# Attention in two halves, a residual from tokens on chip, and small loads on another queue

## The edit

Attention is done for four key heads (u = 0, 1) at a time, with a step of its own for scores, for the normalization ("probs"), for the transposes and for the product with the values, in groups 2, 3 and 4. The first residual, alpha times x, is multiplied out of the transposed tokens that already lie in SBUF (`x_own`) against alpha times the identity, where before it was a load (`x_res`) against that matrix. Four matrices of 128 x 128 (identity, ones, a triangle, alpha times the identity) are made by GpSimd and no longer part of the loaded constants. The loads of the rows, the constants, the own tokens and the features are started by ScalarE, and SyncE begins with the ring.

```diff
@@ -88,9 +88,9 @@
 WIDE_TILES = [KT] * 6 + [2 * KT, KT] + [KT] * 6 + [KT_H + 1]
 
 
-K_ID, K_ONES, K_AFTER, K_PAST, K_WIN, K_QSUM = 0, 128, 256, 384, 512, 640
-K_SEL, K_KEYS, K_TRI, K_CAUSAL, K_DIAG, K_VALID, K_ALPHA = 768, 896, 1024, 1056, 1120, 1152, 1154
-K_WIDTH = 1282
+K_PAST, K_WIN, K_QSUM, K_SEL, K_KEYS = 0, 128, 256, 384, 512
+K_TRI, K_CAUSAL, K_DIAG, K_VALID = 640, 672, 736, 768
+K_WIDTH = 770
 
 F_CONV = 0
 F_BIAS = F_CONV + SSD_GROUPS * FEATS * CONV_TAPS
...
@@ -160,9 +160,11 @@
     extra[SSD_GROUPS, 1].append(("y_norm", (1,), 0))
     extra[SSD_GROUPS, 2].append(("y_turn", (1,), 1))
     extra[2, 0].append(("q_turn", (), 1))
-    extra[2, 3].append(("scores", (), 2))
-    extra[3, 0].append(("p_turn", (), 2))
-    extra[3, 3].append(("attend", (), 2))
+    for u in range(2):
+        extra[2 + u, 1].append(("scores", (u,), 1))
+        extra[2 + u, 2].append(("probs", (u,), 0))
+        extra[2 + u, 4].append(("p_turn", (u,), 1))
+        extra[3 + u, 0].append(("attend", (u,), 1))
 
     for g in range(SSD_GROUPS):
         for f in range(FEATS):
...
@@ -222,13 +224,16 @@
         x_hl = sbuf("x_hl", KT, 2, SEQ, dtype=F32R)
         mixer_end = place[0]
         x_own = sbuf("x_own", KT, REACH + OWN)
-        x_res = sbuf("x_res", QUAD_W)
         weights_place = list(place)
         w_hi = sbuf("w_hi", 2, HALF, dtype=F32R)
         w_lo = sbuf("w_lo", 2, HALF, dtype=F32R)
         x_raw = sbuf("x_raw", 2, KT // 2, SEQ, at=weights_place)
         assert weights_place[0] <= place[0]
         cst = sbuf("cst", K_WIDTH)
+        ident = sbuf("ident", P)
+        ones = sbuf("ones", P)
+        after = sbuf("after", P)
+        alpha_eye = sbuf("alpha_eye", P)
         feat = sbuf("feat", F_WIDTH)
         rows = sbuf("rows", R_SMALL)
         small = sbuf("small", R_SMALL)
...
@@ -375,10 +379,6 @@
         @block.sync
         def _(sp_eng):
-            sp_eng.dma_start(cst[:], a["consts"]).then_inc(consts_landed, 16)
-            sp_eng.dma_start(rows[0:QUADS], a["rows"]).then_inc(consts_landed, 16)
-            sp_eng.dma_start(feat[:], a["feat"]).then_inc(consts_landed, 16)
-
             def source(kind, details):
                 if kind == "dt":
                     return a["w_dt"]
...
@@ -412,8 +411,6 @@
                 if (kind,) + details == ("wide", W_PA, 0):
 
                     sp_eng.dma_start(ln_rows[0:QUADS], a["ln_rows"]).then_inc(consts_landed, 16)
-                if c == RING:
-                    sp_eng.dma_start(x_res[:], a["x_res"]).then_inc(consts_landed, 16)
             for n in range(2):
                 cols = slice(QUAD_W // 2 * n, QUAD_W // 2 * (n + 1))
                 sp_eng.wait_ge(ln_out, 2 + n)
...
@@ -423,8 +420,17 @@
         @block.gpsimd
         def _(pool):
+            nc.gpsimd.memset(ones[:], 1.0).then_inc(pool_step, 1)
+            nc.gpsimd.memset(alpha_eye[:], ALPHA).then_inc(pool_step, 1)
             nc.gpsimd.memset(kz[:], 0.0).then_inc(kz_zeroed, 1)
             nc.gpsimd.memset(sqrt_warm[:], 1.0).then_inc(warm_set, 1)
+            pool.wait_ge(pool_step, 2)
+            nc.gpsimd.affine_select(ident[:], ones[:], [[-1, P]], ALU.is_equal, 0.0, base=0, channel_multiplier=1
+                                    ).then_inc(consts_made, 1)
+            nc.gpsimd.affine_select(after[:], ones[:], [[-1, P]], ALU.is_gt, 0.0, base=0, channel_multiplier=1
+                                    ).then_inc(consts_made, 1)
+            nc.gpsimd.affine_select(alpha_eye[:], alpha_eye[:], [[-1, P]], ALU.is_equal, 0.0, base=0, channel_multiplier=1
+                                    ).then_inc(consts_made, 1)
 
 
         @block.tensor
...
@@ -461,8 +467,8 @@
                 if k == 0 and w >= 2:
                     wait_wide_taken(pe, w - 2)
                 if w == W_PB and k == 0:
-                    wait_turn_taken(pe, turn_of["attend",] + 1)
-                    wait_turn_taken(pe, turn_of["attend",])
+                    for u in range(2):
+                        wait_turn_taken(pe, turn_of["attend", u])
                 if w == W_PA and k % KT == 0:
                     wait_turn_taken(pe, turn_of["y_turn", k // KT])
                 if w == W_O and k == 0:
...
@@ -472,13 +478,15 @@
                 if w == W_DOWN and k == 0:
                     for r in range(len(HIDDEN_ROUNDS)):
                         wait_turn_taken(pe, turn_of["h_turn", r])
-                residual = {W_O: x_res, W_DOWN: x1}.get(w)
-                if k == 0 and residual is not None:
-
-                    if w == W_O:
-                        pe.wait_ge(consts_landed, 96)
+                residual = w in (W_O, W_DOWN)
+                if k == 0 and w == W_O:
                     for j in range(QUADS):
-                        pe.matmul(wide(w)[OWN * j:OWN * j + OWN, :], cst[:, K_ALPHA + OWN * j:K_ALPHA + OWN * (j + 1)], residual[:],
+                        for b in range(QUADS):
+                            pe.matmul(wide(w)[OWN * j:OWN * j + OWN, P * b:P * b + P], x_own[:, QUADS * j + b, REACH:REACH + OWN],
+                                      alpha_eye[:], start=b == 0, stop=False, skip_group_check=True)
+                elif k == 0 and w == W_DOWN:
+                    for j in range(QUADS):
+                        pe.matmul(wide(w)[OWN * j:OWN * j + OWN, :], alpha_eye[:, OWN * j:OWN * (j + 1)], x1[:],
                                   start=True, stop=False)
                 n = HIDDEN_ROUNDS[(w - W_GU) // 2] if W_GU <= w < W_DOWN else QUAD_W
                 first = 0
...
@@ -489,7 +497,7 @@
                 weights = chunk_here(c)
                 for j in range(QUADS):
                     mm = pe.matmul(wide(w)[OWN * j:OWN * j + OWN, first:first + n], stationary(w, k), weights[:, n * j:n * j + n],
-                                   start=k == 0 and residual is None, stop=last)
+                                   start=k == 0 and not residual, stop=last, skip_group_check=w == W_O)
                 mm.then_inc(chunk_used, 1)
 
             def split_half(m, *chunk):
...
@@ -552,10 +560,11 @@
                     split_products(y_ps, SSD_HEADS, "dt")
                 elif kind == "dt_turn":
                     pe.wait_ge(dt_summed, 1)
+                    pe.wait_ge(consts_made, 3)
                     begin_turn(t)
                     for m in range(2):
                         mm = pe.transpose(turn(t)[:, SSD_HEADS * m:SSD_HEADS * (m + 1)], proj[0:SSD_HEADS, P * m:P * (m + 1)],
-                                          cst[0:SSD_HEADS, K_ID:K_ID + SSD_HEADS])
+                                          ident[0:SSD_HEADS, 0:SSD_HEADS])
                     mm.then_inc(turn_done, 1)
                 elif kind == "kv":
                     for m in range(2):
...
@@ -626,27 +635,27 @@
                 elif kind == "scores":
                     wait_turn_taken(pe, turn_of["q_turn",])
                     wait_turn_taken(pe, turn_of["k_turn",])
-                    for u in range(2):
-                        begin_turn(t + u)
-                        for n in range(4):
-                            pair, odd = divmod(4 * u + n, 2)
-                            mm = pe.matmul(turn(t + u)[:, KEYS * n:KEYS * n + KEYS], q_t[:, pair, :], kz[:, odd, pair, :],
-                                           start=True, stop=True)
-                        mm.then_inc(turn_done, 1)
+                    u = details[0]
+                    begin_turn(t)
+                    for n in range(4):
+                        pair, odd = divmod(4 * u + n, 2)
+                        mm = pe.matmul(turn(t)[:, KEYS * n:KEYS * n + KEYS], q_t[:, pair, :], kz[:, odd, pair, :],
+                                       start=True, stop=True)
+                    mm.then_inc(turn_done, 1)
                 elif kind == "p_turn":
-                    pe.wait_ge(prob_ready, 1)
-                    for u in range(2):
-                        turn_tiles(t + u, [prob[:, 4 * u + n, :] for n in range(4)])
+                    u = details[0]
+                    pe.wait_ge(prob_ready, u + 1)
+                    turn_tiles(t, [prob[:, 4 * u + n, :] for n in range(4)])
                 elif kind == "attend":
 
-                    for u in range(2):
-                        wait_turn_taken(pe, turn_of["p_turn",] + u)
-                        begin_turn(t + u)
-                        for n in range(4):
-                            pair = (4 * u + n) // 2
-                            mm = pe.matmul(turn(t + u)[:, P * n:P * n + P], v_tm[:, P * pair:P * pair + P], prob_t[:, 4 * u + n, :],
-                                           start=True, stop=True)
-                        mm.then_inc(turn_done, 1)
+                    u = details[0]
+                    wait_turn_taken(pe, turn_of["p_turn", u])
+                    begin_turn(t)
+                    for n in range(4):
+                        pair = (4 * u + n) // 2
```

(95 more changed lines are left out.)

## The program it belongs to

```python
def token_mixer(x, ...):
    z, xbc, dt, q, k, v, ga, gb = split(x @ w_in)
    y_ssd = ssd_branch(z, xbc, dt)                          # 64 heads in 8 groups
    y_att = sliding_window_sink_attention(q, k, v, sinks)   # 32 query heads, 8 key heads, 128 keys
    merged = sigmoid(ga) * (y_ssd @ w_pa) + sigmoid(gb) * (y_att @ w_pb)
    return merged @ w_o

def sliding_window_sink_attention(q, k, v, sinks):
    s = einsum('bclkgd,bcskd->bkgcls', q, k_band) * ATT_SCALE
    p = softmax(concatenate([where(valid, s, -inf), sink], axis=-1), axis=-1)[..., :-1]
    return einsum('bkgcls,bcskd->bclkgd', p, v_band)

x = layer_norm(alpha * x + token_mixer(x), ln1_g, ln1_b)
x = layer_norm(alpha * x + (silu(x @ w_gate) * (x @ w_up)) @ w_down, ln2_g, ln2_b)
```

## Baseline

| what | value |
|---|---|
| time, median of 3 runs | 1078.09 us (1076.67 to 1078.82) |
| span of the profiled execution, slowest core | 1064.8 us |
| spans of the 8 cores | 1059.0 to 1064.8 us |
| TensorE, matmuls | 782.0 us busy (73%) |
| VectorE | 280.3 us (26%) |
| ScalarE | 202.5 us (19%) |
| moved by the DMA engines | 353.14 MB, mean 332 GB/s |
| share of DMA in the chain that ended last | 61% |
| mean granted TensorE clock, both dies | 0.75 of full speed |

### Profiler output for the unedited kernel

The page is one execution under the profiler, slowest core; times in us unless marked ns, Lnnn a source line. Parts: engine busy times, 40 slices in busy tenths (PEclk is TensorE's granted clock), DMA queues, the critical chain, the costliest instruction groups (busy, mean ns, idle before and its releaser), DMA issues.

```text
span 1064.8 us, 10471 instructions; the slowest of 8 cores (1059.0 to 1064.8 us)
## 1 busy us (share of the span) xinstructions
PE 782.0 (73%) x4429; PEld 365.3 (34%) x4429; DVE 280.3 (26%) x476; ACT 202.5 (19%) x297; POOL 1.2 (0%) x6
## 2 busy tenths in 40 slices
PE   2777897988989999698956766656565656656665
PEld 0445575765757677576600101000000100100000
DVE  0342744547456655464500001000000000000001
ACT  2232523334343533242300100000000000000000
POOL 0000000000000000000000000000000000000000
PEclk9999898989999999899965565555655555565556
DMA  8999999999999999999999999999999999999994
GB/s 286 340 338 335 343 337 334 343 343 303 340 314 338 343 337 327 342 343 333 341 340 341 335 342 343 335 338 342 337 343 338 341 329 344 338 333 344 339 335 169
DMA packets 50462, 353.14 MB, mean 332 GB/s; under 512 B 5608, under 2 KB 5996, under 8 KB 10860
## 3 DMA queue, kind: packets, MB, share of 16 engines
q1 hardware_dynamic: 50416, 352.48, 97.8%
HBM read 352.19 MB, written 0.26 MB: 331 GB/s over the span
## 4 chain that ended last, share of the span: by engine, by line
DMA 61%; PE 28%; DVE 6%; ACT 3%; issue 2%; SPq 1%; DVEq 0%; ACTq 0%
DMA ring_sb<-w_gu 16%; DMA ring_sb<-w_tall 11%; DMA ring_sb<-w_down 11%; PE wide_ps L491 9%; PE tall_ps L510 9%; DMA ring_sb<-w_pa 7%; DMA ring_sb<-w_gu_last 6%; PE tall_ps L512 4%; DMA ring_sb<-w_o 3%; DMA ring_sb<-w_dt 3%; DMA ring_sb<-w_down_last 2%; DMA ring_sb<-w_kv 2%; PE y_ps L617 2%; DVE conv_sb L866 2%; ACT w_hi_sb L694 2%
## 5 line engine op out<-in xcount | busy, mean ns | idle before, releaser
L491 PE MATMUL wide_ps<-ring_sb,x_t_sb 128*32 128x512 f32 (+1 forms) x768 | 165.5, 959 | 101.8 <-DMA ring_sb<-w_gu 72.9
L510 PE MATMUL tall_ps<-x_hl_sb,w_hi_sb 128*128 128x512 f32 x640 | 233.9, 405 | 8.5 <-DVE proj_sb L853 4.8
L512 PE MATMUL tall_ps<-x_hl_sb,w_lo_sb 128*128 128x256 f32 x640 | 181.4, 283 | 0.0
L969 DVE TENSOR_TENSOR w_lo_sb<-ring_sb,w_hi_sb 128x1024 fp32r<-128x1024 f32 (+1 forms) x98 | 116.9, 1214 | 216.5 <-ACT w_hi_sb L694 216.3
L510 PEld LDWEIGHTS tall_ps<-x_hl_sb,w_hi_sb 128*128 128x128 f32 x640 | 121.6, 190 | 70.4 <-issue 37.3
L694 ACT ACTIVATE w_hi_sb<-ring_sb 128x1024 fp32r<-128x1024 f32 (+1 forms) x98 | 100.7, 1045 | 158.8 <-PE tall_ps L512 78.2
L512 PEld LDWEIGHTS tall_ps<-x_hl_sb,w_lo_sb 128*128 128x128 f32 x640 | 121.6, 190 | 0.0
L491 PE MATMUL wide_ps<-ring_sb,hidden_t_sb 128*32 128x512 f32 (+1 forms) x360 | 80.3, 984 | 48.5 <-DMA ring_sb<-w_down 47.7
L491 PEld LDWEIGHTS wide_ps<-ring_sb,x_t_sb 128*32 128x32 f32 x768 | 20.1, 140 | 243.5 <-DMA ring_sb<-w_gu 164.6
L491 PE MATMUL wide_ps<-ring_sb,x_own_sb 128*32 128x512 f32 x640 | 89.6, 665 | 15.2 <-DMA ring_sb<-w_wide 15.2
L1041 DVE TENSOR_TENSOR hidden_sb<-gate_h_sb,wide_ps 128x512 f32<-128x512 f32 (+1 forms) x3 | 1.9, 643 | 270.9 <-PE wide_ps L491 270.9
(11 more groups left out here) (161 smaller groups left out, 411.3 us busy)
## 6 DMA issues: line engine op xcount, KB each, us to landing
ring_sb<-w_wide SPq DMA_DIRECT2D x80, 1024.0 KB, 17.0
ring_sb<-w_gu SPq DMA_DIRECT2D x64, 1024.0 KB, 29.1
ring_sb<-w_tall SPq DMA_DIRECT2D x48, 1024.0 KB, 16.6
ring_sb<-w_down SPq DMA_DIRECT2D x43, 1024.0 KB, 28.8
ring_sb<-w_pa SPq DMA_DIRECT2D x32, 1024.0 KB, 22.6
ring_sb<-w_gu_last SPq DMA_DIRECT2D x32, 768.0 KB, 22.8
ring_sb<-w_pb SPq DMA_DIRECT2D x16, 1024.0 KB, 18.1
ring_sb<-w_o SPq DMA_DIRECT2D x16, 1024.0 KB, 29.2
```

Source lines behind the costliest of these rows:

```text
L491: mm = pe.matmul(wide(w)[OWN * j:OWN * j + OWN, first:first + n], stationary(w, k), weights[:, n * j:n * j + n], start=k == 0 and residual ...
L510: pe.matmul(bank, hi[:, cols], x.rearrange("p o t -> p (o t)"), start=m == 0 and k == 0, stop=False, skip_group_check=True)
L512: mm = pe.matmul(bank[:, 0:SEQ], lo[:, cols], x[:, 0, :], start=False, stop=m == 1 and k == KT // 2 - 1, skip_group_check=True)
L969: V.tensor_tensor(w_lo[:, m, 0:n], ring[:, slot, cols], w_hi[:, m, 0:n].bitcast(F32), ALU.subtract).then_inc(lo_done, 1)
```

## Forecast, written ahead of the run

The prediction took the kernel to be bound by its weight stream, with TensorE keeping pace. Fewer bytes 1.5, fewer dry stretches around the attention 1.7 and an earlier ring 0.3 summed to 3.5 us, giving 1074.6 us, range 1071.8 to 1077.4.

## Timing with the edit

The kernel now needs 0.72% less time.

The kernel after takes 1066.3 us (median of 20 executions, 1063.56 to 1070.06), the kernel before 1076.72 us beside it (20 executions, 1064.82 to 1081.12). The ratio is 0.9928, 95% interval 0.9911 to 0.9944; it leaves out executions in which all cores of a die were disturbed, so it is nearer to 1 than the two medians are.

What follows compares the result with a forecast made beforehand.

Steps and rivals of the forecast that it cites:

- keeps pace: Stretch from 200 to 240 us: TensorE, busy 35.98 of 40 us, keeps up with a weight stream of 344 GB/s.
- The holes in the stream around the attention: 246-250, 254-258 and 307-312 us: the stream runs dry, losing 3.0 us together, of which 1.7 us would be saved.
- The reason given for the holes: First two holes: VectorE does all heads' softmax, steps of 1.22 us, before the next weight split; ScalarE changes tables.
- The fewer bytes: Anywhere in the stream: smaller constants and no residual load, 0.524 MB less at about 340 GB/s, 1.5 us.
- starting the ring ahead of the small loads: Order of the loads: only reorders the same bytes, given 0.3 us.
- The rival: Attention halves: ScalarE's extra table switches, 1.28 us a load, make splits late, 1080.5 us; slower by over 0.2% has 0.07.
- two dry stretches: Rival's claim: splits late in both groups leave the stream dry twice more, 1.3 us each.
- the late small load: Rival's claim: a small first load is held up by the ring; no size of its own given.

## Review

### Why the prediction was wrong

The direction was right, the size was not: 1074.6 us was forecast, a gain of 3.5 us from 1078.09, with a range down to 1071.8 us; the kernel takes 1066.3 us, against 1076.72 for the kernel before beside it.

The main cause of the measured outcome: TensorE no longer stops twice for a PSUM buffer (`turn_ps`), and on cores whose clock is lowered to 0.81 those stops set the end. The new attention alone, with the loads and the residual as before, took 1066.55 us against 1074.54. Before, the scores and the products with the values each took two of three PSUM buffers in a row, right behind the state-space scores; the second half had to wait 3.1 and 3.2 us until VectorE had copied these out. On cores with a mean clock of 0.70 to 0.735 the median span was 1071.9 us with both waits and 1062.3 us with the new attention alone. With two schedule lines moved and nothing halved, which takes away both waits and leaves the softmax in one block, it was 1062.3 us too, and the kernel took 1065.85 us; with only the products with the values moved, which takes away one wait, it was 1066.6 us.

It takes both, the waits and the lowered clock. In one execution of the kernel before, a core with a mean clock of 0.722 and one with 0.745 made the same two waits, of 3.1 and 3.2 us and of 3.4 and 3.5 us. Between 230 and 340 us the first lost 16.4 us of stream, by its GB/s against 340, and ended at 1077.4 us; the second lost 0.7 us and ended at 1057.1 us.

Point by point:

- That TensorE "keeps pace" with the stream is the step that failed. It was read from 200 to 240 us at a clock of 0.91, with TensorE busy for 35.98 of 40 us. That profile had a span of 1064.8 us, though the timed median of the same kernel was 1078.09 us, and this gap was not asked about. In a second profile six cores had a lowered clock, and in the same stretch TensorE was busy for 40.00 of 40 us at 0.81. What it lost in a stop it couldn't win back.
- The holes in the stream around the attention were seen, and their size was taken from that same profile: 3.0 us, of which 1.7 would be saved. On cores at 0.74 or more the new attention alone saved nothing, 1060.5 us against 1060.5, so 1.7 us was too much there and, with 9.6 us between 1071.9 and 1062.3, far too little on those at 0.70 to 0.735.
- The reason given for the holes, VectorE's long softmax ahead of the weight splits, was wrong. Left whole and only begun two tall chunks earlier it took 8.8 us on VectorE and cost nothing, and at its old place TensorE, on a core at the lowered clock, waited for no split. The two waits for a buffer, 3.4 and 3.5 us, stand in the profile that the prediction read, and it names neither. The chain was: the state-space scores in the third buffer, VectorE's copy of them late, TensorE still, its clock down to 0.50 (the 1.2 GHz level) for the next chunks, ring slots late, stream dry.
- What one stop costs can be added up from rows. At the scores: 3.1 us of waiting, then 2.08 us in place of 1.24 for four products and 3.64 in place of 2.31 for two wide chunks, 5.2 us in all. At the products with the values: 3.2 us and 3.60 in place of 2.31, 4.5 us. The sum, 9.7 us, is near the 9.6 us between 1071.9 and 1062.3.
- One wait put back into the kernel after gave 1065.2 us on such cores, from 1062.6, over only 8 spans. It left the median time as it was (1066.12 us): two of its six executions had no such core. With only the products with the values moved, the wait that was left cost 4.3 us, 1066.6 against 1062.3. A single wait is thus worth less than half of two; that the second stop meets a TensorE that is still behind from the first is argued from the stream's 72 GB/s after it, against 220 after the first, not shown by itself.
- The fewer bytes were put at 1.5 us. Residual, constants and order of the loads without the attention gave a ratio of 0.9975 with an interval of 0.9941 to 1.0009, and 1070.2 us on cores at the lowered clock against 1071.9. This fits 1.5 us and doesn't prove it; on cores at 0.74 or more it gave 1060.4 against 1060.5. The 0.3 us for starting the ring ahead of the small loads is in the same run and was not measured by itself.
- The rival, that more changes of ScalarE's tables make the splits late, did not come about: with the new attention TensorE was busy for 25.00 of 25 us, and from 226 to 345 us it waited for nothing. The rival's price of 1080.5 us is not added up: its two dry stretches, 2.6 us, less the 1.5 us of the bytes make 1079.2, and the late small load would have to make the rest.

The Trainium skill, in "TensorE: Matmul & The Clock Gate", Part 1, tells of a limiter that holds a die's cores at 13/16 of the clock under load of many cores, and advises to budget dense matmuls on all cores at 1.95 GHz. This case agrees as to the level: 0.81 in the windows. In the stretch where the prediction read 35.98 of 40 us at 0.91, a core at 0.81 was busy for 40.00 of 40. It does not agree that a whole die goes together: in the second profile of the kernel before, from 200 to 240 us, cores 0 and 1 were at 0.81 where cores 2 and 3 of the same die were at 0.96.

### What to carry to other kernels

Hold the span of a profile against the timed median before taking sizes from it; where they are 10 us apart, look at what differs between executions, first at each core's clock. A ring of few PSUM buffers in a fixed order makes a step wait for the slowest reader among its forerunners: a step that takes two buffers at once belongs where all of them have quick readers, and moving it can do as much as halving it. A stop of 3 us costs more than 3 us on TensorE, since the clock is at its lower level for the next instructions; here it was free only where the engine had slack at the clock that it was granted.

### What was not expected of the hardware

The granted clock differs between pairs of cores and between executions of one program: 0.68 to 0.76 as a mean over the span, with neighbours (0 and 1, 4 and 5, and so on) mostly alike. The whole spread of the kernel before, 1064.82 to 1081.12 us, is of the size of this effect, from 1060.5 us at 0.74 or more over 1071.9 to 1076.2 us below 0.70, and taking away two waits shrank it to 1063.56 to 1070.06 us.

The small loads came later when ScalarE began them beside the ring, not sooner: TensorE's first product, which waits for them, started at 7.88 us in the kernel before and here at 21.72 us (start, us, engine, line, operation; in brackets what ended the idle time):

```profile
21.72 1.03 PE L554 MATMUL turn_ps<-rows_sb,cst_sb 4*128 4x200 f32 x2 [21.72 <-DMA feat_sb<-feat]
```

The Trainium skill, in "DMA: Bandwidth & Descriptors", section "Issuing engines are not separate DMA queues", says that loads begun by several engines run on the same 16 DMA engines and interleave; this trace fits that, with the small loads all there only at 21.72 us beside the ring's. It cost nothing that shows, since the ring had ten slots to fill and the stream ran on: 316 GB/s from 8 to 20 us, 322 before.
